# The second chunk's triangular solve: grouping the products with the carried state and moving those with keys and values

### Which function is being tuned?

```python
    def step(state, inp):
        r_t, w_t, k_t, v_t, kk_t, a_t = inp
        sa = jnp.einsum('bhij,bhj->bhi', state, -kk_t)
        state = (state * w_t[:, :, None, :]
                 + sa[..., None] * (kk_t * a_t)[:, :, None, :]
                 + v_t[..., None] * k_t[:, :, None, :])
        y_t = jnp.einsum('bhij,bhj->bhi', state, r_t)
        return state, y_t
...
    state0 = jnp.zeros((B, H, N, N), f32)
    _, y = lax.scan(step, state0, (sf(r_h), sf(w_h), sf(k_h), sf(v_h), sf(kk), sf(a_h)))
```

### Which lines change?

`wkv_out` runs the eight products with keys and values first and then, in the second chunk, the eight with the state. The key-and-value products of the second chunk's right-hand side leave their place after the wait for `s0` and are issued inside the first chunk's solve, four heads after its second group of small products and four after its third; they open the PSUM banks 2 and 3, and the products with the state add to them later. In both chunks the products go through a new function `keys_values`, by bank instead of alternating between the two banks, and only the first product of a bank has the start flag, only the last the stop flag.

```diff
--- before.py
+++ after.py
@@ -839,7 +839,8 @@
                     h = 2 * m + par_
                     mm(o[p0:p0 + HD, m * P:(m + 1) * P], vtok[:, c, h * HD:(h + 1) * HD], ktr[c][:, q, P:2 * P],
                        start=m == 0, stop=False, skip_group_check=True)
-                    if c:
+                if c:
+                    for q, par_, m, p0 in heads:
                         mm(o[p0:p0 + HD, m * P:(m + 1) * P], s0[p0:p0 + HD, m, :], kr[p0:p0 + HD, m, 1, 1, :],
                            start=False, stop=False, skip_group_check=True)
                 if c == 0:
@@ -848,6 +849,15 @@
                         mm(B(6)[p0:p0 + HD, m * HD:(m + 1) * HD], kitok[:, h * HD:(h + 1) * HD],
                            vtok[:, 0, h * HD:(h + 1) * HD], start=m == 0, stop=False, skip_group_check=True)
 
+            def keys_values(c, par_):
+
+                for m in range(RT):
+                    h = 2 * m + par_
+                    last = mm(B(2 + par_)[:, m * HD:(m + 1) * HD], ktr[c][:, 4 * par_ + m, 0:P],
+                              vtok[:, c, h * HD:(h + 1) * HD], start=m == 0, stop=c == 0 and m == RT - 1,
+                              skip_group_check=True)
+                return last
+
             def group_centre(c, bank):
 
                 pe.wait_ge(S("yo_copied"), c + 1)
@@ -869,12 +879,13 @@
                     pe.wait_ge(S("ktr_ready"), 4)
                 else:
                     pe.wait_ge(S("s0_ready"), 1)
-                for q, par_, m, p0 in heads:
-                    h = 2 * m + par_
-                    o = B(2 + par_)[:, m * HD:(m + 1) * HD]
-                    last = mm(o, ktr[c][:, q, 0:P], vtok[:, c, h * HD:(h + 1) * HD], start=True, stop=c == 0)
-                    if c:
-                        last = mm(o, kr[p0:p0 + HD, m, 1, 0, :], s0[p0:p0 + HD, m, :], start=False, stop=True)
+                if c == 0:
+                    keys_values(0, 0)
+                    last = keys_values(0, 1)
+                else:
+                    for q, par_, m, p0 in heads:
+                        last = mm(B(2 + par_)[:, m * HD:(m + 1) * HD], kr[p0:p0 + HD, m, 1, 0, :], s0[p0:p0 + HD, m, :],
+                                  start=False, stop=m == RT - 1, skip_group_check=True)
                 last.then_inc(S("r_done"), 1)
                 if c == 0:
                     for c_ in range(TT):
@@ -899,11 +910,15 @@
                     last = mm(B(1)[HD:P, q * HD:(q + 1) * HD], off[c][0:HD, q, :], uu[0:HD, q, :],
                               start=True, stop=True)
                 last.then_inc(S("w_done"), 1)
+                if c == 0:
+                    keys_values(1, 0)
                 pe.wait_ge(S("w_copied"), 2 * c + 2)
                 for q in range(8):
                     last = mm(B(5)[HD:P, q * HD:(q + 1) * HD], xt_inv[c][HD:P, q, :], w2[HD:P, q, :],
                               start=True, stop=True)
                 last.then_inc(S("w_done"), 1)
+                if c == 0:
+                    keys_values(1, 1)
                 pe.wait_ge(S("u_ready"), c + 1)
                 if c == 0:
                     for q, par_, m, p0 in heads:
```

### What did one profiled run look like?

The page is one execution under the profiler, slowest core; times in us unless marked ns, Lnnn a source line. Parts: engine busy times, 40 slices in busy tenths (PEclk is TensorE's granted clock), DMA queues, the critical chain, the costliest instruction groups (busy, mean ns, idle before and its releaser), DMA issues.

```text
span 1626.2 us, 20404 instructions
## 1 busy us (share of the span) xinstructions
PE 1534.3 (94%) x8422; PEld 789.7 (49%) x8423; DVE 341.4 (21%) x670; ACT 287.0 (18%) x451; POOL 36.4 (2%) x86
## 2 busy tenths in 40 slices
PE   6999899899999999999999999999999999999998
PEld 3885684653333333333333333333333785788443
DVE  2253541132121211121121111211112232311002
ACT  2223312112121211111111111111111142100000
POOL 5000110000000000000000000000000000000000
PEclk9999998979999999999999999999999999999999
DMA  9633114949999999999999999999999822444420
GB/s 353 242 127 104 53 55 150 410 202 429 428 428 428 428 428 429 428 428 428 429 428 429 428 428 429 428 428 429 428 428 425 302 104 104 156 155 156 155 104 26
DMA packets 75037, 503.22 MB, mean 309 GB/s; under 512 B 5278, under 2 KB 8496, under 8 KB 50416
## 3 DMA queue, kind: packets, MB, share of 16 engines
q1 hardware_dynamic: 72240, 498.22, 74.5%
q10 hardware_dynamic: 2752, 4.34, 0.8%
HBM read 501.49 MB, written 1.05 MB: 309 GB/s over the span
## 4 chain that ended last, share of the span: by engine, by line
PE 70%; DMA 24%; DVE 3%; ACT 1%; ACTq 1%; issue 0%; SPq 0%; DVEq 0%
DMA ring<-in_w_gate_up 24%; PE psum L1055 16%; PE psum L1091 9%; PE psum L1301 6%; PE psum L1316 5%; PE psum L600 5%; PE psum L1123 3%; PE psum L1007 3%; PE psum L991 2%; PE psum L533 2%; PE psum L1258 2%; PE psum L924 2%; PE psum L1326 2%; PE psum L1048 1%; PE psum L729 1%; PE psum L647 1%
## 5 line engine op out<-in xcount | busy, mean ns | idle before, releaser
L1055 PE MATMUL psum<-ring,work 128*64 128x512 f32 x2048 | 457.2, 597 | 43.7 <-DMA ring<-in_w_gate_up 43.7
L1055 PEld LDWEIGHTS psum<-ring,work 128*64 128x64 f32 x2048 | 140.5, 137 | 359.0 <-issue 269.6
L1091 PE MATMUL psum<-ring,work 128*64 128x512 f32 x1024 | 226.8, 595 | 1.6
L2052 DVE TENSOR_SCALAR work<-psum 128x512 f32<-128x512 f32 x32 | 22.1, 692 | 630.3 <-PE psum L1055 630.3
L1091 PEld LDWEIGHTS psum<-ring,work 128*64 128x64 f32 x1024 | 71.3, 137 | 136.5 <-issue 130.0
L1588 ACT ACTIVATE work<-work 128x512 f32<-128x512 f32 x32 | 20.1, 629 | 443.6 <-DVE work L2052 443.6
L1301 PE MATMUL psum<-xT,ring 128*128 128x256 f32 x448 | 96.9, 379 | 0.0
L1301 PEld LDWEIGHTS psum<-xT,ring 128*128 128x128 f32 x448 | 85.0, 190 | 11.5
L1316 PE MATMUL psum<-ring 128*128 128x512 f32 x192 | 82.6, 592 | 0.0
L600 PE MATMUL psum<-hT,ring 128*128 128x256 f32 (+1 forms) x368 | 80.4, 380 | 1.1 <-DMA ring<-in_w_in 1.1
L600 PEld LDWEIGHTS psum<-hT,ring 128*128 128x128 f32 (+1 forms) x368 | 68.3, 186 | 13.3 <-ACT hT L1391 1.3
(11 more groups left out here) (418 smaller groups left out, 1259.7 us busy)
## 6 DMA issues: line engine op xcount, KB each, us to landing
ring<-in_w_gate_up SPq DMA_DIRECT2D x128, 2048.0 KB, 31.9
ring<-in_w_down SPq DMA_DIRECT2D x72, 2048.0 KB, 35.3
ring<-in_w_ada SPq DMA_DIRECT2D x12, 2048.0 KB, 9.9
ring<-in_w_up SPq DMA_DIRECT2D x8, 2048.0 KB, 7.5
ring<-in_w_in SPq DMA_DIRECT2D x6, 2048.0 KB, 13.5
ring<-in_w_out SPq DMA_DIRECT2D x4, 2048.0 KB, 7.9
ring<-in_w_in_sb SPq DMA_DIRECT2D x4, 2048.0 KB, 22.7
ring<-in_w_mem_kv SPq DMA_DIRECT2D x1, 2048.0 KB, 9.3
```

The source lines that it names most:

```text
L1055: ins = mm(B(1 + u)[CAP * h:CAP * (h + 1), :], xe[:, k % 4, k // 4, :], w[:, k % 2, c0:c0 + 512], start=False, stop=k == KT - 1)
L1091: last = mm(B(3)[CAP * h:CAP * (h + 1), :], act[:, k % 4, k // 4, :], w[:, k % 4, 512 * h:512 * (h + 1)], start=k == 0, stop=k == KT - 1)
```

### How long did it take before?

| what | before |
|---|---|
| median of 3 runs | 1631.56 us (1627.78 to 1632.87) |
| the profiled execution, its time | 1627.95 us |
| its span in the profile | 1626.2 us |
| TensorE busy (matmuls) | 1534.3 us, 94% |
| VectorE, ScalarE busy | 341.4 us, 287.0 us |
| chain that ended last: TensorE, transfers | 70%, 24% |
| granted TensorE clock, 234 to 241, 241 to 246, 246 to 250, 250 to 258 us | 1.00, 0.88, 0.50, 0.90 |
| L890, 32 matmuls of 64x64 operands, 64 columns, second chunk, in the chain | 1.08 us, from 252.80 |
| ScalarE's copy L1532 of their result, second chunk | from 253.93, 0.60 us |
| DMA in the experts' stage, most slices | 428 GB/s |

### Did it help?

Faster: a run takes 1.0% less time than it did.

The changed kernel takes 1613.1 us (median of 4 runs, 1611.33 to 1617.76), the kernel before 1631.32 us (median of 4, 1627.78 to 1632.87). The ratio on record is 0.9898, 95% interval 0.9883 to 0.9913: 1.0% faster, or about 16.6 us, where the medians are 18.2 us apart. A second set of runs, with its own runs of the kernel before, gave 1614.98 against 1629.88 us, ratio 0.9903 (0.9879 to 0.9926). The profiled executions span 1612.9 and 1626.2 us, 13.3 us apart.

The account below looks back on a forecast made before the run. The prediction took TensorE to bound the kernel around the change: 4.3 us (right-hand side) - 0.4 (overrun) + 3.5 (output) = 7.4 us gain, giving 1624.3 us, range 1620.5 to 1629.0.

Parts of the forecast that it names:

- That TensorE sets the end, and time won in the solve passes on: From 240.19 to 261.30 us the chain of waits is all TensorE work, so time won there should reach the end.
- Grouping the right-hand side and moving its products with keys and values away: Second chunk's first alternating stretch, 241.06 to 248.31 us: about 5.8 us at full clock becomes 1.5, gain 4.3 us.
- Filling the first chunk's waits: Two moved batches of 0.97 us before first-chunk waits of 0.68 and 1.06 us overrun them, giving back 0.4 us.
- Grouping the output's products: Second chunk's second alternating stretch, 254.94 to 260.71 us: 5.77 us shrinks, gain 3.5 us.
- the row of 1.08 us: Row read as 32 small 64x64 products of 64 columns, used to put eight grouped state products at about 1.2 us.
- if the clock dip costs as much as before, only over other instructions: Condition on the 7.4 us sum: the granted clock's fall, 0.50 from 246 to 250 us, keeps its cost.
- The stronger dip that the forecast named as its danger: Half clock through centring and products up to 282 us loses some 12 us, about 1637 us; slower had chance 0.04.

### Why was the prediction wrong, and the time came out so low?

The kernel became about 15 to 18 us faster where 7.4 us, at most 11, had been forecast. The main cause is the one that was forecast: shorter work in the second chunk at full clock, 8.3 us, of which 6.6 come from eight products of one shape in a row instead of shapes in turn and 1.7 from the move of eight products into two waits of the first chunk. But 3.0 us more in the solve, and another 3.4 behind it, came with TensorE's clock, which the forecast had held to be unchanged.

- That TensorE sets the end, and time won in the solve passes on. Right: what the profiles won up to the output projection, 11.6 us, is still there at the start of the router and of the experts, and the experts' first transfers start that much earlier, counted from the first right-hand side (issued at 310.16 instead of 320.10 us, though this profile came 1.75 us later to that point).
- Grouping the right-hand side and moving its products with keys and values away: a gain of 4.3 us at full clock was forecast, with 1.5 us for the eight products with the state that stay. They took 1.04, so 5.8 - 1.04 = 4.8 us: 2.8 by grouping (with both kinds grouped in place the stretch would take 1.93 + 1.04 us) and 1.93 by the move. A bound from the larger products with keys and values (1.93 us) was too far from the smaller shape; eight output products of 64 rows, also x16 in the records, take 1.02.
- Filling the first chunk's waits: 0.4 us was to be given back, 0.19 was.
- Grouping the output's products: 3.5 us forecast, 5.77 - 2.04 = 3.73 measured, and with this part alone the kernel took 1625.88 against 1629.79 us. One reading behind the 3.5 was wrong: the row of 1.08 us has 32 MATMUL records, which are 16 products of 64 columns and not 32. The eight state products, taken at 1.2 us, took 1.02.
- The step that failed: "if the clock dip costs as much as before, only over other instructions". In the changed kernel there was no dip over the second solve, in two profiles of two. Against the first profile of before that is 1.45 us in the right-hand side (7.25 - 5.8), 0.95 in the centring and 0.64 in the product behind it: 3.0 us. A second profile of before had two dips there and was another 1.5 us longer. The stronger dip that the forecast named as its danger, half clock through the centring and on to 282 us, did not come.
- Why the dip went: the move filled the two waits of the first chunk's solve, 0.68 and 1.06 us. With the products grouped but left in the second chunk these waits stayed, the clock fell to 0.50 for ten us right behind them and cost 4.8 us. With the same second chunk but the waits filled by a first computation of the same products, the clock stayed at 1.00 and the stretch was 4.6 us shorter. In all, the clock stayed up over this way in three profiles of three with the waits filled and fell in five of five with them open. So the move, which was priced at a gain of 1.93 us for the second chunk less what it overran in the first, was worth 6.5 us against grouping alone. The Trainium skill, "TensorE: Matmul & The Clock Gate", section "HAM oscillation — how this bites in real kernels", advises, for matmuls with few rows that wait for transfers, to restructure the loop so that TensorE stays busy and its clock stays up. These two runs agree with the advice, in another case: waits of about one microsecond for ScalarE and VectorE between short products.
- Between the router and the experts 2.4 us of gain, and 1.0 us at the first expert, were in the profile of the changed kernel and not in the forecast. Both are clock. The code there is the same in all kernels, and the way from the first router product to the experts' first product took 25.6 us in both profiles of before, 23.2 in both of the changed kernel, and 21.0 to 27.2 in the four variants. Whether the change brings these 3.4 us about, by where the work falls, or two pairs agreed by chance, is open.

The profiles add up: 11.6 us in the solve and the products behind it, 0.1 up to the router, 2.4 and 1.0 at the experts, less 1.75 us by which the changed kernel's profile came later to the solve, is the 13.3 us between the spans. A second pair of profiles is 16.4 us apart, 1.5 of it from the second dip of before. The medians say 18.2 us in one set of runs and 14.9 in the other, with runs of one kernel 4 to 7 us apart in each; what the 18.2 holds beyond the profiles is not shown.

Why the shapes in turn cost: at full clock each product of the two stretches took 0.36 us in the kernel before, against 0.24 and 0.13 in rows of one shape, and where the order was shifted by one head, so that no product added to the area just written, it still took 0.36 us, and two of one shape in a row took 0.37 together. The Trainium skill, "TensorEngine Tiling (Array Packing)", section "Tiling Modes", says that changing the tiling mode, not just the tile, drains TensorE. The traces fit this, though they can't show a drain itself: in the output's stretch of the kernel before the weight load stands idle for 0.17 us ahead of each change of shape,

```profile
255.23 0.19 PEld L843 LDWEIGHTS psum<-ring,work 64*64 64x64 f32 x2 [0.17 <-issue]
```

and in the changed kernel, where the shape changes once between the two groups, once. In the right-hand side the weight loads are longer and such idle time shows only at the first change. How much of the 0.36 us is the change, and how much is that products of one shape overlap in a row (0.13 us each where the operands have 64 rows or 64 columns), no run tells apart.

Left open: whether the alternating stretch also pulls the clock down, and when waits pull it down at all. In the second profile of before, and in the two variants that alternate, the clock fell a second time near 249.5 us, some seven us after the end of TensorE's last wait. No run filled the waits and kept the alternation. And in the kernel whose products alternate shifted by one head, the waits of the second chunk's last steps, with TensorE busy 2.84 of 5 us, were followed by no fall, where the other seven profiles have one.

### What carries over to other kernels?

Group small products by the shape of their operands before anything else: here each change of shape made a run of it cost 0.36 us, whether it held one product or two. Price a move of independent products into waits by two sums, the work that it takes away from the later stage and the clock that the filled waits keep there; here the second (4.8 us) was more than twice the first (1.9 us). When a profile shows the granted clock at half over busy work, look a few microseconds back for waits ahead of it, and take a second profile before a dip is counted as a constant: the kernel before had one dip in one profile and two in the other.

### What did the runs show of the hardware that was not expected?

- Waits of 0.68 and 1.05 us, with TensorE busy 1.27 of 3 us, were followed by about ten us at 1.2 GHz, though TensorE was busy without a gap in them. Waits of 0.68 to 0.79 us, with TensorE busy 2.84 of 5 us, were in one profile followed by none at all.
- Two products of one shape between changes of shape took 0.37 us, one took 0.36.
- The same instructions ahead of the first expert took 21.0 to 27.2 us in eight profiles, by where the clock rose and fell. Single runs of one kernel, the one that computed the moved products twice, lay up to 14 us apart (1607.41 to 1621.61), with mean granted clocks of 0.992 and 0.984; no trace of the shortest was kept, so where its time went is not shown.
